# Finer interleaving of residual, high and low parts in the norms of a two-layer trunk

## The diff under test

Three things move in the three norms between stages; no work is added or taken away.

- VectorE's `scale` and `residual` cover two chunks at a time, eight pairs, in place of groups of 1, 1, 2, 3, 4 and 5 chunks. The low parts of the preceding pair stand one behind `scale` and one behind `residual`. The second half of the low weight piece is made in the fifth pair.
- On TensorE the second tile follows one chunk behind the first, not two.
- ScalarE makes the first half of the next high weight piece behind chunk 11, not chunk 12.

```diff
-                behind = 2 if norm else 10
+                behind = 1 if norm else 10
                 pe.wait_ge(lo_ready, 2 * base + 1)
                 for k in range(KC + behind):
                     j = k - behind
...
                         high(k)
                         if k:
                             squares(k - 1)
-                        if k == 12:
+                        if k == 11:
                             after((0,))
...
                     split_lo(1, FULL, piece, 0, 1)
                     take_r(norm - 1, r_post)
-                    scale(norm - 1, 0, 1)
-                    residual(norm - 1, 0, 1)
-                    scale(norm - 1, 1, 2)
-                    residual(norm - 1, 1, 2)
-                    x_low(norm, 0)
-                    scale(norm - 1, 2, 4)
-                    residual(norm - 1, 2, 4)
-                    x_low(norm, 1)
-                    x_low(norm, 2)
-                    scale(norm - 1, 4, 7)
-                    x_low(norm, 3)
-                    residual(norm - 1, 4, 7)
-                    x_low(norm, 4)
-                    x_low(norm, 5)
-                    scale(norm - 1, 7, 11)
-                    residual(norm - 1, 7, 11)
-                    x_low(norm, 6)
-                    x_low(norm, 7)
-                    split_lo(1, FULL, piece, 1)
-                    x_low(norm, 8)
-                    dve.wait_ge(weighed, norm // 2)
-                    scale(norm - 1, 11, KC)
-                    x_low(norm, 9)
-                    residual(norm - 1, 11, KC)
-                    for k in range(10, KC):
+                    for k in range(0, KC, 2):
+                        if k == KC - 4:
+                            dve.wait_ge(weighed, norm // 2)
+                        scale(norm - 1, k, k + 2)
+                        if k:
+                            x_low(norm, k - 2)
+                        residual(norm - 1, k, k + 2)
+                        if k:
+                            x_low(norm, k - 1)
+                        if k == 8:
+                            split_lo(1, FULL, piece, 1)
+                    for k in range(KC - 2, KC):
                         x_low(norm, k)
                     split_lo(0, FULL, piece + 1)
                 take_r(norm, r_pre)
```

## The computation

```python
def _rms(x):
    xf = x.astype(jnp.float32)
    return xf * lax.rsqrt(jnp.mean(xf * xf, axis=-1, keepdims=True) + NORM_EPS)

def rmsnorm(x, gain):
    return (_rms(x) * gain.astype(jnp.float32)).astype(x.dtype)

    for layer in range(DEPTH):
        u = rmsnorm(h, mix_norm_pre[layer])
        if layer % 2 == 0:
            u = hybrid_mixer(u, ...)
        else:
            u = retention_mixer(u, ...)
        h = h + rmsnorm(u, mix_norm_post[layer])
        u = swiglu(rmsnorm(h, ffn_norm_pre[layer]), ffn_w_gate[layer], ffn_w_up[layer],
                   ffn_w_down[layer])
        h = h + rmsnorm(u, ffn_norm_post[layer])
    return h[:, N_META:]
```

## The kernel as it stood

| | us |
|---|---|
| median of 3 runs | 3068.68 |
| lowest, highest | 3064.82, 3070.66 |
| the profiled execution's own time | 3068.77 |
| its span in the profile | 3066.9 |
| TensorE busy | 3011.7 (98%) |
| VectorE busy | 1707.6 (56%) |
| ScalarE busy | 1372.2 (45%) |
| share of TensorE in the chain of waits | 92% |

### One profiled run, no edit

How to read it: one execution, slowest core, us unless ns; L and a number is a source line. 1 busy time by engine, 2 the same in 40 slices (tenths; PEclk the granted TensorE clock), 3 DMA queues, 4 the chain that set the end, 5 groups by cost and what they waited for, 6 DMA issues and landing times.

```text
span 3066.9 us, 61982 instructions
## 1 busy us (share of the span) xinstructions
PE 3011.7 (98%) x24167; PEld 2948.8 (96%) x24167; DVE 1707.6 (56%) x2452; ACT 1372.2 (45%) x2026; POOL 168.5 (5%) x177
## 2 busy tenths in 40 slices
PE   8999999999999999999999999999999999999998
PEld 7879999989999999999999999999999999999998
DVE  4787675565554455545655555554456555455545
ACT  4545454553343343344444444444444443434343
POOL 0011110010000000000011111110000000000000
PEclk9999999999999999999999999999999999999999
DMA  5313222434445544445444444444544455545554
GB/s 187 111 49 116 82 103 87 155 124 176 170 161 179 180 174 175 174 162 177 141 165 154 161 164 161 155 163 165 188 147 172 179 190 174 196 179 191 182 175 150
DMA packets 77504, 482.53 MB, mean 157 GB/s; under 512 B 8933, under 2 KB 11365, under 8 KB 32624
## 3 DMA queue, kind: packets, MB, share of 16 engines
q1 hardware_dynamic: 77360, 481.21, 44.0%
q0 software_dynamic: 64, 0.21, 0.0%
HBM read 479.29 MB, written 2.10 MB: 157 GB/s over the span
## 4 chain that ended last, share of the span: by engine, by line
PE 92%; DVE 5%; ACT 2%; issue 1%; DMA 1%; POOL 0%; DVEq 0%; SPq 0%; POOLq 0%; ACTq 0%
PE ps L448 91%; DVE w_lo L1725 1%; DVE h L1796 1%; DVE u L1790 1%; ACT w_hi L1119 0%; PE ps L1053 0%; DVE bias L1953 0%; DVE x_lo L1783 0%; DVE r_post L1735 0%; POOL sq_sum L2468 0%; PE ps L667 0%; ACT x_hi L1169 0%; DMA raw<-in_w_heads 0%; ACT w_hi L1535 0%; DMA raw<-in_w_latent 0%
## 5 line engine op out<-in xcount | busy, mean ns | idle before, releaser
L448 PE MATMUL ps<-x_hi,w_hi 128*128 128x272 f32 (+1 forms) x4992 | 1453.1, 291 | 14.9 <-DVE w_lo L1725 11.9
L448 PE MATMUL ps<-x_lo,w_hi 128*128 128x272 f32 (+1 forms) x4992 | 1434.5, 287 | 7.7 <-DVE x_lo L1783 7.5
L448 PE MATMUL ps<-x_hi,w_lo 128*128 128x272 f32 (+1 forms) x4992 | 1428.8, 286 | 0.0
L1725 DVE TENSOR_TENSOR w_lo<-raw,w_hi 128x1024 fp32r<-128x1024 f32 (+2 forms) x952 | 1031.1, 1122 | 373.7 <-ACT w_hi L1119 358.1
L1119 ACT ACTIVATE w_hi<-raw 128x1024 fp32r<-128x1024 f32 (+1 forms) x902 | 849.5, 973 | 481.5 <-PE ps L448 394.6
L448 PEld LDWEIGHTS ps<-x_hi,w_hi 128*128 128x128 f32 x4992 | 943.9, 189 | 34.0 <-issue 24.3
L448 PEld LDWEIGHTS ps<-x_lo,w_hi 128*128 128x128 f32 x4992 | 942.5, 189 | 15.4 <-DVE x_lo L1783 13.1
L448 PEld LDWEIGHTS ps<-x_hi,w_lo 128*128 128x128 f32 x4992 | 943.9, 189 | 0.7
L448 PE MATMUL ps<-mid_hi,w_hi 128*128 128x256 f32 (+1 forms) x1920 | 546.1, 284 | 0.0
L448 PE MATMUL ps<-mid_hi,w_lo 128*128 128x256 f32 (+1 forms) x1920 | 546.0, 284 | 0.0
L448 PE MATMUL ps<-mid_lo,w_hi 128*128 128x256 f32 (+1 forms) x1920 | 544.8, 284 | 0.0
(11 more groups left out here) (256 smaller groups left out, 2196.9 us busy)
## 6 DMA issues: line engine op xcount, KB each, us to landing
raw<-in_w_up SPq DMA_DIRECT2D x176, 1024.0 KB, 4.8
raw<-in_w_ret_in SPq DMA_DIRECT2D x96, 1024.0 KB, 4.8
raw<-in_w_down SPq DMA_DIRECT2D x128, 704.0 KB, 4.0
raw<-in_w_heads SPq DMA_DIRECT2D x32, 1024.0 KB, 4.8
raw<-in_w_ret_out SPq DMA_DIRECT2D x32, 1024.0 KB, 4.8
raw<-in_w_mix_early SPq DMA_DIRECT2D x16, 768.0 KB, 4.3
raw<-in_w_latent SPq DMA_DIRECT2D x8, 1024.0 KB, 5.0
raw<-in_w_dsa SPq DMA_DIRECT2D x16, 256.0 KB, 2.6
```

What stands on the lines that cost most here:

```text
L448: return nc.tensor.matmul(o, lhs, rhs, start=start, stop=stop)
L1725: V.tensor_tensor(w_lo[:, slot, cut], raw[:, slot, cut], w_hi[:, slot, cut], ALU.subtract).then_inc(lo_ready, count)
```

## Timing with the edit

About level: a run takes 0.26% less time than it did.

The changed kernel takes 3060.95 us (median of 9 runs, 3058.06 to 3062.37) against 3068.49 us (median of 9 runs of the kernel before, 3064.82 to 3072.07). The ratio is 0.9974, with a 95% interval of 0.9963 to 0.9984: faster by 0.26%, or 7.54 us.

The account below looks back on a forecast made before the run. In the norms TensorE's pace, 2.4 us a pair against VectorE's 2.1, was to bound the changed kernel. Three norms at 3.1 us give 9, less 1 to 2 for the clock, leaving 7.5: 3061 us, range 3055 to 3066.5.

Parts of the forecast that it names:

- The gain of a norm: Low part of chunk 15 in norm 4 at 1473.6 against 1476.68: 3.1 us a norm, 9 in all.
- the first matmul: Start of norm 4: after scale and residual of two chunks, then x_hi, near 1455.0, about 0.5 us later than before.
- the low part of chunk 1: TensorE in norm 4: taken near 1456.75, then fourteen chunks at 1.2 us each up to chunk 15.
- The weight half in the fifth pair: VectorE in a norm: about 1.2 us, uses up the lead gathered by then, so VectorE should not hold TensorE again.
- A product and a residual were priced at 0.64 us each: VectorE's pair in a norm: scale and residual 0.64 us each start to start, within about 2.1 us a pair.
- The shorter trail of the second tile is worth little: End of a norm: chunk 15's low part, not the pair's end, releases the next weight half; little more gain.
- One to two us taken off for the halved clock: TensorE in the norms: a halved clock would now cost time directly, no longer hidden by VectorE; 1 to 2 us off.
- Outside the three norms nothing changes: Rest of the kernel: no change there, so the forecast is three times the change of one norm.

## Afterwards

### Why the prediction was right, and where it was not

The measured outcome is a gain of 7.54 us (3068.49 to 3060.95), where 3061 was forecast. The main cause is VectorE's new order in the three norms between stages. Before, it worked in groups of up to five chunks, and in norm 4 the low part of chunk 10 started 3.18 us after its high part was ready, since the product and the residual over chunks 11 to 15 stood ahead of it; TensorE was held until then. The new order goes by pairs, which take 2.10 us for two chunks, under TensorE's 2.42, and never hold it after the start. A norm is measured here from the start of the post norm's reciprocal to the start of the pre norm's. The new VectorE order with the old trail of two chunks (and ScalarE's weight half where the change puts it) took 3059.83 us with norms of 25.47, 25.48 and 24.25 us; the old order with the new trail took 3066.18 us, a ratio to the kernel before of 0.9998 (0.9988 to 1.0008), with norms of 28.52, 28.53 and 27.41. The kernel before has 28.50, 28.49 and 27.41, the changed one 25.55, 25.54 and 24.31.

**The gain of a norm, forecast at 3.1 us and 9 in all, because VectorE's pairs would keep under TensorE's pace: right.** It measured 2.95, 2.95 and 3.10, together 9.00. The parts were close as well. From the end of the post norm's reciprocal the first matmul was forecast at 2.2 us and came at 2.42 (before, at 1.72), the low part of chunk 1 at 3.95 and came at 3.98, that of chunk 15 at 20.8 and came at 20.93 (before, 23.88). The weight half in the fifth pair (1.13 us start to start) was absorbed by VectorE's lead: in norm 4 TensorE waited for nothing between its first matmul and the end of the pair of tiles. Two readings in this sum were a little off. A product and a residual were priced at 0.64 us each; a product directly ahead of its own residual took 0.82 in the kernel before, and the 0.64 came about only because the new order puts a low part between them. In the first pair there is none, it took 0.83, and that is most of the 0.22 us by which the first matmul came late. From there to the low part of chunk 1 it took 1.56 us where 1.75 was forecast, so that the close 3.98 is partly luck.

**The shorter trail of the second tile is worth little: right.** The point that releases the next weight half is the last low part of the first tile, and between chunk 1 and chunk 15 TensorE does the same matmuls with either trail. What the trail saved behind that point came back as a wait of 0.70 us for the low weights of the fourth tile.

**One to two us taken off for the halved clock: wrong.** The step was that TensorE's clock would go on falling in the norms and that this would now cost time. The second half is true: with the warm-up matmuls left out, the changed kernel's norms were 1.19, 2.25 and 1.16 us longer, and a stretch of 4 us at a granted clock of 0.50, TensorE busy all through, held 16 matmuls instead of 30. But the first half failed. With the pairs the granted clock was 1.00 through all three norms, as TensorE idled some 1.0 us ahead of its first matmul and then no more, where before it had stood still for 1.22 us once more ahead of chunk 1's low part. Why the clock stays up is not shown further: in norm 6 the kernel before stood still for 1.14 us at the same place and kept 1.00. Nor had the fall cost the kernel before anything: kept busy in those gaps, at a clock of 1.00 from the reciprocal's end on, its norms were 28.50, 28.52 and 27.41 us, unchanged, and norm 6, in which the clock had not fallen, gained as much as the others. The Trainium skill, "TensorE: Matmul & The Clock Gate", Part 1, says that the default state is throttled and activity releases it. The runs agree in part: leaving out the warm-up matmuls brought the low level (0.50) into all three norms, while the gap of 1.14 us in norm 6 did not. What the low level costs depended here on which engine set the pace.

**"Outside the three norms nothing changes": wrong.** The retention stage took 1.04 us longer (804.20 against 803.16 us from the pre norm's reciprocal to the next post norm's). In each looped round one VectorE product started some 0.12 us late and the round took about that much longer; in the first two of them TensorE is seen to wait at the next low weights, 0.30 and 0.18 us. It is the place of the loop in VectorE's program: 18 waits put ahead of it in the kernel before brought the same delay (804.19 us) with the norms unchanged, and 14 more in the changed kernel took it away (803.16 us). So the forecast of 7.5 us came from 9 less a term of 1.5 for the clock that was not there, and the measured 7.96 of the traces from 9.00 less 1.04 that was not foreseen. The total was right partly because two misses of like size stood against each other.

**Not taken apart.** ScalarE's weight half behind chunk 11 instead of 12 was not run alone; it was in every kernel that had the pairs. That it brings nothing is argued: the 2.95 us of norm 4 are all there at the low part of chunk 15 (23.88 less 20.93), and before the change TensorE waited for nothing behind chunk 10, while this half stands behind chunk 11. In the trace of the changed kernel it starts at 1461.85 and delays the next high part to 1462.81, about 0.4 us past the residual, and VectorE reaches that chunk's low part at 1463.40 without a wait. That it costs nothing is read from this, not shown by a run. Within VectorE's new order, the size of the groups, the place of the low parts between them and the place of the weight half were changed together, so no run shows what each is worth.

### What to carry to other kernels

Where two engines walk the same chunks, compare their paces per chunk, start to start, and cut the feeding engine's groups so that its pace stays under that of the engine it feeds. Look also at what stands ahead of the part that the other engine needs next, as with chunk 10 here. Large groups save little (in the kernel before a product over five chunks took 1.48 us start to start, 0.30 a chunk, against 0.32 in a pair) and make the consumer wait and then run late for the rest of the stage. Judge a clock drop by who sets the pace in that stretch: it was free while VectorE did and cost 1.2 to 2.3 us a norm once TensorE did. And measure the stages that a change doesn't touch, from one fixed instruction to another, since a shift of code alone moved one of them by 1.04 us.

### What the runs showed of the hardware that was not expected

The same two VectorE instructions in a hardware loop stood 1.35 or 1.47 us apart, repeatably in every round, by nothing but how many VectorE instructions lie ahead of the loop (0 or 32 more than in the kernel before: 1.35; 18 more: 1.47). From the pre norm's reciprocal that ends norm 4 to the next post norm's, the four kernels with 18 more instructions ahead of the loop (three with the pairs, one with waits alone) took 804.19 to 804.21 us, the four with 0 or 32 more 803.16 to 803.21. The Trainium skill, "Runtime: NRT & Kernel Launch", Instruction fetch mechanics, says that an engine's instructions come in fixed blocks that its sequencer fetches by itself, mostly hidden. The delay at one fixed place in the loop would suit a boundary of such a kind, but no run here shows where one lies or what the 0.12 us is; that stays open.
